# Square sums and four half-tile scalings of the norm stages put on GpSimd instead of VectorE in a one-core hybrid decoder layer

### What is the reference?

```python
def rmsnorm(x, g):
    y = x * lax.rsqrt(jnp.mean(x * x, axis=-1, keepdims=True) + NORM_EPS)
    return y * g

def swiglu(x, w_gate, w_up, w_down):
    return (jax.nn.silu(x @ w_gate) * (x @ w_up)) @ w_down

h = swiglu(rmsnorm(x, ffn1_pre_norm), ffn1_w_gate, ffn1_w_up, ffn1_w_down)
x = x + 0.5 * rmsnorm(h, ffn1_post_norm)
h = hybrid_mixer(rmsnorm(x, mix_pre_norm), ...)    # attention and a state-space scan
x = x + rmsnorm(h, mix_post_norm)
h = swiglu(rmsnorm(x, ffn2_pre_norm), ffn2_w_gate, ffn2_w_up, ffn2_w_down)
x = x + 0.5 * rmsnorm(h, ffn2_post_norm)
```

### Which lines change?

For half 0 of t1 and of t3 the seven `a_sum` steps go to GpSimd, and for both halves of t1 the seven `sum` steps each. In t3 the `scale` steps of tiles 1, 3, 5 and 7 of half 1 go to GpSimd as well. GpSimd, whose work was over by then, runs its part of the planner's list at the end. The planner is told 1.31 us for each such step in place of 0.69. What is computed stays the same.

```diff
-        POOL_SCALES = {"t1": (), "t3": ()}
+        POOL_SCALES = {"t1": (), "t3": ((1, 1), (1, 3), (1, 5), (1, 7))}
...
                     add("DVE", "acc", ("acc", h, d), 0.69, ("down_lo" if d < 4 else "down", h, d))
                     add("ACT", "a_sq", ("a_sq", t, h, d), 0.63, ("acc", h, d), dead)
                     if d:
-                        add("DVE", "a_sum", ("a_sum", t, h, d), 0.69,
+                        add(*(("DVE", "a_sum") if h else ("POOL", "a_sum")), ("a_sum", t, h, d), 0.69 if h else 1.31,
                             ("a_sq", t, h, d), ("a_sum", t, h, d - 1) if d > 1 else ("a_sq", t, h, 0))
...
                     if k:
-                        add("DVE", "sum", ("sum", t, h, k), 0.69, ("sq", t, h, k), ("sq", t, h, 0))
+                        add("POOL", "sum", ("sum", t, h, k), 1.31, ("sq", t, h, k), ("sq", t, h, 0))
...
-            elif step == "sum":
-                sum_half(v, *e)
...
             turn_pool(g, "t2")
+            for step, *e in END["POOL"]:
+                tail_pool(g, step, e)
```

### Where does the old version spend its time?

How to read it: one execution, slowest core, us unless ns; L and a number is a source line. 1 busy time by engine, 2 the same in 40 slices (tenths; PEclk the granted TensorE clock), 3 DMA queues, 4 the chain that set the end, 5 groups by cost and what they waited for, 6 DMA issues and landing times. The chain is left out here.

```text
span 2444.8 us, 29433 instructions
## 1 busy us (share of the span) xinstructions
PE 2283.6 (93%) x10358; PEld 1852.0 (76%) x10358; DVE 1783.9 (73%) x2666; ACT 844.2 (35%) x1299; POOL 271.8 (11%) x204
## 2 busy tenths in 40 slices
PE   5999999999999999999989777997699999999996
PEld 4788888888878777778778565885488888888885
DVE  7777777777688877777573577777877777777766
ACT  5322222222253655556213443223332222222222
POOL 3000000000001333323000245201300000000000
PEclk9999999999999999999999888998799999999998
DMA  3111111111431010101112323212311111111122
GB/s 145 39 52 52 51 51 51 51 52 51 137 114 52 18 35 18 35 18 36 43 43 95 122 78 105 85 44 99 116 35 52 52 51 51 51 55 60 42 101 105
DMA packets 52325, 155.60 MB, mean 64 GB/s; under 512 B 5904, under 2 KB 7952, under 8 KB 50064
## 3 DMA queue, kind: packets, MB, share of 16 engines
q1 hardware_dynamic: 52240, 154.51, 18.9%
HBM read 133.18 MB, written 21.30 MB: 63 GB/s over the span
## 5 line engine op out<-in xcount | busy, mean ns | idle before, releaser
L967 DVE TENSOR_TENSOR acc<-psum,acc 128x512 f32<-128x512 f32 x288 | 197.9, 691 | 160.9 <-PE psum L580 158.1
L578 PE MATMUL psum<-act_hi,tile_hi 128*128 128x512 f32 x704 | 277.0, 394 | 13.2 <-DVE acc L602 8.3
L579 PE MATMUL psum<-act_lo,tile_hi 128*128 128x512 f32 x704 | 275.7, 392 | 0.0
L580 PE MATMUL psum<-act_hi,tile_lo 128*128 128x512 f32 x704 | 275.5, 391 | 0.0
L682 ACT CAST t_hi<-t_raw 128x512 fp32r<-128x512 f32 x144 | 89.5, 622 | 313.7 <-DVE t_raw L823 306.3
L578 PEld LDWEIGHTS psum<-act_hi,tile_hi 128*128 128x128 f32 x704 | 133.3, 189 | 45.5 <-DVE acc L602 11.9
L580 PEld LDWEIGHTS psum<-act_hi,tile_lo 128*128 128x128 f32 x704 | 133.1, 189 | 27.9
L579 PEld LDWEIGHTS psum<-act_lo,tile_hi 128*128 128x128 f32 x704 | 133.2, 189 | 27.3
L1804 DVE TENSOR_TENSOR probs_t_lo<-psum,probs_t_hi 128x512 fp32r<-128x512 f32 x144 | 96.7, 686 | 55.3 <-ACT probs_t_hi L1730 55.3
L704 ACT ACTIVATE sum<-sum 128x512 f32<-128x512 f32 x72 | 45.6, 633 | 246.1 <-DVE sum L921 151.4
L454 PE MATMUL psum<-norm_hi,plain_hi 128*128 128x512 f32 x288 | 112.0, 389 | 0.0
(11 more groups left out here) (369 smaller groups left out, 5788.5 us busy)
## 6 DMA issues: line engine op xcount, KB each, us to landing
tile_lo_raw<-in_d SPq DMA_DIRECT2D x40, 512.0 KB, 4.3
gate_raw<-in_gu SPq DMA_DIRECT2D x36, 512.0 KB, 3.8
up_raw<-in_gu SPq DMA_DIRECT2D x72, 256.0 KB, 3.6
raw_tile<-in_w_xz SPq DMA_DIRECT2D x19, 512.0 KB, 3.6
gate_up_lo_raw<-in_gu SPq DMA_DIRECT2D x8, 1024.0 KB, 5.1
cum_rows<-cum_scratch SPq DMA_DIRECT2D x8, 1024.0 KB, 4.9
raw_tile<-in_w_out SPq DMA_DIRECT2D x16, 512.0 KB, 3.6
raw_tile<-in_w_att SPq DMA_DIRECT2D x11, 512.0 KB, 3.5
```

Of the source, the lines that this page charges most:

```text
L578: pe.matmul(o, w_h[:, s, d, :], a_h[:, s, x], start=(s == 0), stop=False)
L579: pe.matmul(o, w_h[:, s, d, :], a_l[:, s, x], start=False, stop=False)
L580: mm = pe.matmul(o, w_l[:, s, d, :], a_h[:, s, x], start=False, stop=(s == 1))
L967: v.tensor_tensor(x, banks(4 + d % 4), x, ALU.add).then_inc(sem(p + "_acc"), 1)
```

### How long did it take before?

| what | value |
| --- | --- |
| time, median of 3 (lowest to highest) | 2446.83 us (2446.62 to 2446.88) |
| profiled execution, time / span | 2446.62 us / 2444.8 us |
| PE (TensorE matmul) busy | 2283.6 us, 93% |
| DVE (VectorE) busy | 1783.9 us, 73% |
| ACT (ScalarE) busy | 844.2 us, 35% |
| POOL (GpSimd) busy | 271.8 us, 11% |
| mean granted clock of TensorE | 0.972 |

### Did it help?

The kernel now needs 0.98% more time.

The changed kernel takes 2469.49 us, median of 6 runs (2468.80 to 2478.16), beside 2446.86 us for the kernel before (2446.58 to 2448.17): +22.6 us by the medians; the ratio of the runs' means is 1.0098, 95% interval 1.0085 to 1.0111. The profiled execution took 2468.39 us with a span of 2466.3 us.

The account below looks back on a forecast made before the run. The prediction took VectorE alone to set the time at the end, and TensorE and VectorE both to be nearly full in t1. +2 us at the end and +5 in t1 made +7, so 2454 us, range 2447 to 2461.

Parts of the forecast that it names:

- reads of GpSimd and of VectorE exclude each other: Moved and remaining VectorE operations read two SBUF operands; such pairs exclude each other, 0.69 us becoming 1.79 behind a GpSimd one.
- The end of the program: After the last row factor only VectorE sets the time; four moved scalings give back 4 x 0.6, cost 4 x 1.1: +2 us.
- Seven square sums of half 0: In t1, beside additions reading PSUM, they need not collide; their 1.28 us chain delays half 0's row factor some 2 to 3 us.
- The fourteen sums: In t1, moved to GpSimd, they cost VectorE 14 x 0.5 = +7 us.
- idle time of VectorE and other TensorE work: In t1, estimated to swallow about half of the 9 to 10 us, leaving +5 us.
- these 9 to 10 us: In t1, +7 us on VectorE from fourteen sums and some 2 to 3 us from the later row factor of half 0.
- the two stretches that the prediction names: In t1, TensorE and VectorE near full: 17.14 and 17.38 us of 19, later 14.51 and 15.00 of 15.
- price of a single hold: For each moved operation beside VectorE's two-SBUF-operand operations: VectorE is spared about 0.6 us and held up about 1.1 us.

### Why was the prediction wrong?

The prediction was 2454 us in a range of 2447 to 2461; 2469.49 was measured, so the direction was right and the size was far too small. The main cause of the +22.6 us: the fourteen sums of squares that GpSimd adds at the end of FFN 1 read two operands from SBUF, and while one runs, a VectorE operation with two SBUF operands that starts behind it waits (called a hold below). TensorE waited for VectorE there, so it stalled, and its clock fell. With each sum replaced by a pair of fills of nearly the same length that read nothing, in the same order on every engine, the stage from the end of FFN 1 to the end of attention took 517.7 us instead of 533.8, beside 513.4 before the change: 16.1 of 20.4 us went with the reads. Over the whole kernel the profiled execution was 14.3 us shorter (2454.06 us instead of 2468.39), and the median of three runs 10.6 us (2458.88 instead of 2469.49); part of the difference is a scan behind attention that took 3.1 us longer.

- That reads of GpSimd and of VectorE exclude each other was forecast, and it held: an operation of 0.75 us took 1.78 us beside a sum in the profile of the changed kernel. The Trainium skill, "SBUF — State Buffer", section "Who interferes with whom", states that a VectorE instruction with two SBUF inputs contends with a GpSimd instruction that reads SBUF, not with one that only writes it; the runs agree on both halves: the sixteen residual steps at the end of FFN 1 took 1130 ns on average with the sums on GpSimd and 744 ns with the fills.
- The end of the program was sized at +2 us for four moved scalings. It was +1.74 us (12.92 to 14.66): four holds of about 1.04 us against four operations of 0.6 us spared. This step was right.
- Seven square sums of half 0 became a chain on GpSimd, and the row factor behind them was put 2 to 3 us later. It came 2.4 us later (ScalarE's copy started at 690.02 instead of 687.58 us), and with only this and the scalings left on GpSimd the stage was 2.5 us longer. This step was right and small.
- The fourteen sums were said to cost VectorE 7 us net. That was too much: the residual, low-part, scaling and weight-splitting groups went from 36.8 to 48.7 us busy between 688 and 776 us, +11.9 or some eleven holds for fourteen sums. The sums that left had taken 9.7 us, counted one by one; as operations overlap by a little where they follow each other, the net is read from VectorE's busy time in the stage: 405.1 us with the fourteen sums alone on GpSimd and 400.2 before, +4.9 us.
- The step that failed is the next one, that idle time of VectorE and other TensorE work would swallow half of these 9 to 10 us and leave +5 us. The stage lost 20.4 us, and 16.4 us with the fourteen sums alone on GpSimd, over three times what they cost VectorE. The discount had little to stand on: in the two stretches that the prediction names, VectorE was busy for 17.38 of 19 and 15.00 of 15 us. First, the work that left VectorE and the waits that came in did not stand in the same place. Before, most sums ran where TensorE did not wait for VectorE: of the seven of half 0 five ran behind the last low part of that half, from 726 to 731 us. The holds came early, on residual steps and weight splitting ahead of the last product of FFN 1: three holds of about 1.05 us make up 3.15 of the 3.34 us by which that product moved, from 704.37 to 707.71 us. Second, TensorE runs its instructions in the fixed order of the plan: it stood 5.6 us for the activation (1.9 before) and 4.1 us for a low part (0.6 before), and up to 793 us it idled 14.1 us instead of 4.8. Third, the granted clock, 1.00 up to 793 us before, fell to 0.50, the lower of its two levels (1.2 GHz), within each of these gaps and stayed there while TensorE was working again: mean clock 0.56 in the 5.9 and 6.8 us behind the two gaps, which takes 5.6 us.

The prediction's price of a single hold was right, but it added up VectorE's time and then discounted it by TensorE's spare work. For a loss the sum has to be made at the instruction that the next engine waits for, and TensorE's gaps have to be priced with the clock they cost.

What stays open: with the sums back on VectorE the kernel took 2454.1 us, +6.8, of which the stage has 2.5 and the end 1.7, so 2.6 us are not placed. The scan behind attention, whose code is unchanged, took 304.5 to 313.6 us in the profiles of these kernels. The 4.3 us that the stage keeps with the fills are not divided between the later row factor, the new order of steps and a last stretch of low clock. Nor was it isolated how the loss divides between gaps and clock when one is taken away without the other.

### What carries over to other kernels?

Before a step with two SBUF operands goes to GpSimd, list what VectorE does beside it: here operations with two SBUF operands were held by most of the length of GpSimd's (1.04 of 1.28 us), those with one of two operands in PSUM were not (0.68 us beside a sum). A low GpSimd share is room only where VectorE's neighbours read PSUM or where nobody waits for them. A step that runs at low priority, where nobody waits for its engine, costs little; moved to another engine it may come early and hold up the steps that matter.

### What was not expected of the hardware?

A GpSimd fill of 128x512 float32 took 0.53 us and held up none of VectorE's residual and low-part operations, which read two SBUF operands and wrote SBUF beside it; a GpSimd add of the same size took 1.28 us alone and up to 2.70 us at the end of FFN 1, beside a VectorE operation of 2.41 us that had started before it, so the holds go both ways. And TensorE's gap of 5.6 us cost more than its length: the clock was at 0.50 for the 5 us behind it, from 709.1 to about 714.3 us. Shorter gaps differed: in the run with fills the clock stayed at 1.00 behind a wait of 2.5 us at 705.8 us, and fell to 0.50 from about 724.7 to 728.0 us behind one of 2.1 us.
